# A streaming encoder trunk on eight cores: where the first tile's inputs and weights are queued, and where the sample's first steps stand in TensorE's order

## The chip, the cores and the metric

The kernel runs on the 8 cores of one Trainium2 chip, two dies of four cores. Each core runs the same program on its own data and doesn't talk to the others. The metric is the device time in microseconds of the slowest core, from launch to end, as the median of several runs.

## What is computed

One encoder layer. From x, two branches are made on the same RMS-normalised input, gated, merged, projected and added to x:

```python
h = _rmsnorm(x, norm_g)
a, g_a, u, v, g_b, r_a, r_b = jnp.split(h @ w_in, idx, axis=-1)
# branch A: trailing-window mean minus the token, per-group map, scale, gate
pa = einsum('blgc,gcd->blgd', _pool_mix(a, prev_pool, pos0), w_pool) * pool_scale
y_a = (silu(g_a) * pa) @ w_a
# branch B: layer-normalised v, mixed over 128 positions per channel group
v_hat = _layernorm(v, ln_g, ln_b)
y_b = (silu(g_b) * _spatial_gate(u, v_hat, w_s, b_s, chunk)) @ w_b
merged = sigmoid(r_a) * y_a + sigmoid(r_b) * y_b
y = _rmsnorm(x + merged @ w_o, final_g)
```

D_MODEL is 1024, the branches are 512 wide, w_in has 4608 columns. There are 4 prompts of 8192 positions and 32 samples of 64; the last 15 rows of `a` and the sample's `v_hat` are outputs too.

## The kernel before

Each core has half a prompt, 4096 positions in 8 tiles of 512, and 4 samples, one tile of 256 columns. The sample is tile 1, the first prompt tile is tile 0, and the rest follow as tiles 2 to 8. A tile has subtiles of 128 positions, named (tile, subtile); the 16 positions ahead of the core's half are a small block "h" (halo).

All weights stay in SBUF: Win (w_in, loaded as 18 double blocks of 256 columns, named by their first column: C_V, C_V + 256, C_GB, C_U and so on, each 1 MB in f32, cast to 0.5 MB of bf16 on its way), Wa, Wb, Wo. Casting loads, and in before the fourth x subtile, are issued from POOL (queue 0), plain ones from SyncE (queue 1).

A subtile goes this way. ACT squares x with a running sum (`square`); POOL makes the root of it in two small instructions (`prep`, through `root`: `L1153` and the power, `L1156`); DVE scales x by it and by norm_g (`scale`, `L862`, into tile xn); TensorE transposes it in eight pieces (`transposes`, `L399`); ACT or DVE copies the result from PSUM into hT (`evict`, `L672` on ACT, `L850` on DVE). The norm_g row comes by a small DMA and is spread over the partitions by two f32 matmuls with ones (`L536`), which DVE copies out (`L1015`). b_s is spread likewise (bs, `L540`).

Then TensorE makes v, 128 positions by 512 columns: `v_part(ti, s, h)` is half of it, 8 matmuls of 256 columns (`L409`). DVE takes mean and variance (`v_stats`, `L869` and `L871`), POOL makes the root and the negative mean (`L1153`, `L1156`, `L1169`), and ACT writes the normalised tile n (`v_apply`, `L680`; the first one, (0,0), is DVE's, `L1028`). `gb(ti, g)`, `u(ti, g)` and `a_ga(ti, g)` are groups of 128 columns over the whole tile, 8 matmuls each (`L421`, and `L439` for the sample's a with the halo); ACT applies SiLU to gb (`L693`), and DVE multiplies u into it (`gu`, `L878`). `z(ti, g)` mixes v over the positions (`L458`). `wsum` (`L569`) sums the mixing weights WT32, after a memset of their masked part (`L1036`), which waits for the consts' load. `fold(g)` (`L469`) multiplies w_pool into the columns of w_in for `a`, and ACT copies the product into Win (`L746`); `a_ga(1, g)` waits for `fold(g)`. `tails` (`L575`) does the same for the cached rows.

The program is written out by hand for each engine: nothing is scheduled by a planner. The order of the calls is the order of the engine, and semaphores tie the engines together. PSUM has 8 banks; `bank(...)` takes the next one (`turn[0]`), or the one given as `at=`, and waits until what it held was emptied. `fill(b, n)` issues n matmuls of 512 columns whose result nobody reads. The order around the change, tiles 0 and 1, is in `tensor_program`, `scalar_program`, `vector_program`, `pool_program` and `sync_program`, after their helper functions. In before, TensorE's order behind the opening is: v of the first tile, gb(0,0), gb(0,1), u(0,0), T(1,0), u(0,1), v(1,0), wsum, T(1,1), fold(0), tails, v(1,1), gb(1,0), gb(1,1), u(1,0), T(h), u(1,1), z(0,0), z(0,1), a_ga(1,0), fold(1), a_ga(0,0) and so on, where T is the transposes of a subtile.

From tile 2 on, a tile is: v, the out projection of the tile before, a_ga, gb, u and z, then eight steps of `merge_w` and `merge_y`. The change leaves that part alone.

Of the kernel before, what the change touches and what calls it, by code (L numbers as in the profile page):

```python
# [12 lines left out]
P = 128  # L13
# [38 lines left out]
def build_program(NT):  # L52
# [37 lines left out]
    with ExitStack() as st:  # L90
# [50 lines left out]
        for ti, t in enumerate(tiles):  # L141
            b = ti % 2
# [225 lines left out]
        def tensor_program(pe):  # L368
# [62 lines left out]
            def a_ga(ti, g):  # L431
# [12 lines left out]
                if ti == 1 and g == FIRST_G[0]:  # L444
                    turn[0] = 4
# [83 lines left out]
            for i in range(4):  # L529
                b = bank("warm", i, at=i)  # L530
                pe.matmul(out=b[:, 0:P], lhsT=ones[:, :], rhs=ones[:, :], start=True, stop=True)
            for h in range(2):
                b = bank("g%d" % h, at=4 + h)
# [27 lines left out]
            transposes((1, 0))  # L561
            u(0, 1)
            b = bank("v", 1, 0)
            pe.wait_ge(*hTd_sb[1, 0])
            v_part(1, 0, 0)
            v_part(1, 0, 1)
            b = bank("wsum", at=3)
            pe.wait_ge(*set_dve["WT0"])
            pe.matmul(out=b[:, :], lhsT=ones[:, :], rhs=WT32, start=True, stop=True).then_inc(*set_ps.inc("wsum"))  # L569
            transposes((1, 1), 0, 2)  # L570
            turn[0] = 4
            fold(0)
# [4 lines left out]
            b = bank("v", 1, 1)  # L577
            pe.wait_ge(*hTd_sb[1, 1])
            v_part(1, 1, 0)
            v_part(1, 1, 1)  # L580
            gb(1, 0)
            turn[0] = 2
            gb(1, 1)
            turn[0] = 4
            u(1, 0)
            transposes("h", 0, 6)
            u(1, 1)
            turn[0] = 3
# [67 lines left out]
        def scalar_program(act):  # L656
# [124 lines left out]
            v_apply(1, 0)  # L781
# [711 lines left out]
```

## Time and profile before

| | us |
|---|---|
| median of 3 runs | 801.86 (801.36 to 802.35) |
| the profiled execution | 802.55 |
| its span, slowest core (core 2) | 800.8 |
| spans of the 8 cores | 798.7 to 800.8 |

| engine | busy us | share |
|---|---|---|
| TensorE (PE) | 787.5 | 98% |
| weight loads (PEld) | 386.2 | 48% |
| VectorE (DVE) | 493.5 | 62% |
| ScalarE (ACT) | 273.9 | 34% |
| GpSimd (POOL) | 130.7 | 16% |

The span runs from the first to the last instruction of the slowest core; the 1.75 us between it and the execution's own time lie around it. The granted TensorE clock is given as a share of full speed. A matmul's own duration holds some 0.17 us of pipeline, so the pace of a row of matmuls is read from the chain, where one piece begins as the other ends. DMA transfers show up by their queue and by what waits for them.

### The profile page before, as it was taken

How to read it: one execution, taken by the hardware profiler on the slowest of the kernel's cores; microseconds unless marked ns; L12 is line 12 of the kernel's file. 1: busy time of each engine (PE TensorE's matmuls, PEld its weight loads, DVE VectorE, ACT ScalarE, POOL GpSimd, SP SyncE). 2: the span in 40 equal slices, each digit the busy share in tenths (PEclk: the TensorE clock that was granted, in tenths of full speed). 3: DMA queues.
4: the chain of work that ended last, by engine and by line, in shares of the span. 5: the costliest groups of instructions: out<-in, count | busy, mean ns of one | idle time of the engine just before them, and what ended most of it. 6: DMA issues, size and time to landing. Idle time of an engine off the chain costs nothing.

```text
span 800.8 us, 12727 instructions; the slowest of 8 cores (798.7 to 800.8 us)
## 1 busy us (share of the span) xinstructions
PE 787.5 (98%) x3940; PEld 386.2 (48%) x4007; DVE 493.5 (62%) x799; ACT 273.9 (34%) x464; POOL 130.7 (16%) x305
## 2 busy tenths in 40 slices
PE   8999999999999999999999999999999999999997
PEld 4765458444444444444444444444444444444443
DVE  4688447667555855476555855477545856477435
ACT  4453224343314343242414333342423333242222
POOL 5673202220102000210103000210103000220002
PEclk9999999999999999999999999999999999999999
DMA  8999874640131403150241403241141402344002
GB/s 181 202 149 173 183 152 93 245 158 2 39 120 73 139 10 72 78 176 36 28 132 52 158 1 70 90 159 52 27 133 53 158 2 53 105 107 157 1 0 114
DMA packets 50158, 78.72 MB, mean 98 GB/s; under 512 B 31888, under 2 KB 32016, under 8 KB 49837
## 3 DMA queue, kind: packets, MB, share of 16 engines
q1 hardware_dynamic: 44688, 60.83, 24.8%
q0 software_dynamic: 5296, 16.92, 12.6%
q8 instruction: 34, 0.56, 0.3%
q14 instruction: 31, 0.25, 0.1%
q10 hardware_dynamic: 109, 0.16, 0.1%
HBM read 66.93 MB, written 18.50 MB: 107 GB/s over the span
## 4 chain that ended last, share of the span: by engine, by line
PE 96%; DMA 2%; issue 1%; DVE 0%; POOL 0%; ACT 0%; DVEq 0%; POOLq 0%; ACTq 0%
PE ps L421 58%; PE ps L502 14%; PE ps L484 7%; PE ps L492 7%; PE ps L634 6%; PE ps L409 2%; DMA Win<-w_in 1%; PE ps L458 1%; PE ps L439 0%; DMA mg<-norm_g 0%; PE ps L399 0%; PE ps L469 0%; POOL stats L1182 0%; ACT junk L842 0%; DVE xr L986 0%
## 5 line engine op out<-in xcount | busy, mean ns | idle before, releaser
L421 PE MATMUL ps<-hT,Win 128*128 128x512 bf16 (+1 forms) x2221 | 478.7, 368 | 2.7
L421 PEld LDWEIGHTS ps<-hT,Win 128*128 128x128 bf16 x2272 | 221.1, 98 | 238.1
L959 DVE TENSOR_TENSOR SL<-ps,SL 128x512 f32<-128x512 f32 (+1 forms) x72 | 47.7, 662 | 141.4 <-PE ps L484 141.3
L1153 POOL TENSOR_SCALAR stats<-stats 128x1 f32<-128x1 f32 (+1 forms) x102 | 23.2, 228 | 598.3 <-ACT junk L664 278.0
L502 PE MATMUL ps<-Wo,mg 128*128 128x512 bf16 (+1 forms) x505 | 109.9, 376 | 0.8
L729 ACT ACTIVATE SL<-ps 128x512 f32<-128x512 f32 (+1 forms) x72 | 41.3, 573 | 146.2 <-PE ps L421 133.5
L502 PEld LDWEIGHTS ps<-Wo,mg 128*128 128x128 bf16 x520 | 50.9, 98 | 59.6
L979 DVE TENSOR_TENSOR xr<-ps,xr 128x512 f32<-128x512 f32 (+1 forms) x69 | 46.7, 681 | 44.8 <-PE ps L502 41.3
L484 PE MATMUL ps<-fa,Wa 128*128 128x512 bf16 x256 | 65.7, 379 | 0.0
L492 PE MATMUL ps<-s_bf,Wb 128*128 128x512 bf16 x255 | 65.6, 379 | 0.1
L732 ACT ACTIVATE SU<-ps 128x512 f32<-128x512 f32 (+1 forms) x72 | 41.3, 573 | 62.0 <-PE ps L421 61.9
L1156 POOL TENSOR_TENSOR stats<-stats,cols 128x1 f32<-128x1 f32 (+1 forms) x102 | 59.0, 578 | 15.8 <-POOL stats L1153 1.1
L740 ACT ACTIVATE junk<-xr 128x1024 bf16<-128x1024 f32 x33 | 34.9, 1057 | 74.1 <-DVE xr L979 74.1
L963 DVE TENSOR_TENSOR SU<-ps,SU 128x512 f32<-128x512 f32 (+1 forms) x72 | 47.6, 662 | 11.1 <-PE ps L492 11.0
L634 PE MATMUL ps<-Win,hT 128*128 128x512 bf16 x224 | 49.5, 379 | 0.0
L986 DVE SCALAR_TENSOR_TENSOR xr<-xr,stats,fg_row 128x1024 f32<-128x1024 f32 x33 | 42.2, 1278 | 11.6 <-POOL stats L1156 11.6
L970 DVE TENSOR_TENSOR mg<-SL,SU 128x512 bf16<-128x512 f32 x64 | 44.3, 693 | 6.6
L693 ACT ACTIVATE GB<-ps 128x512 f32<-128x512 f32 x32 | 19.1, 597 | 78.9 <-DVE s_bf L896 46.1
L680 ACT ACTIVATE n_buf<-ps,stats 128x512 bf16<-128x512 f32 x31 | 24.1, 776 | 57.5 <-POOL stats L1169 57.5
L862 DVE SCALAR_TENSOR_TENSOR xn<-xr,stats,g_row 128x1024 bf16<-128x1024 f32 x33 | 42.2, 1279 | 1.5 <-POOL stats L1156 1.2
L484 PEld LDWEIGHTS ps<-fa,Wa 128*128 128x128 bf16 x256 | 25.0, 98 | 30.2
L492 PEld LDWEIGHTS ps<-s_bf,Wb 128*128 128x128 bf16 x256 | 25.0, 98 | 30.2
(124 smaller groups left out, 551.8 us busy)
## 6 DMA issues: line engine op xcount, KB each, us to landing
xr<-xp SPq DMA_DIRECT2D x63, 512.0 KB, 8.1
yp<-xr SPq DMA_DIRECT2D x31, 512.0 KB, 2.7
Win<-w_in POOLq DMA_DIRECT2D x16, 512.0 KB, 14.6
Wo<-w_o POOLq DMA_DIRECT2D x2, 1024.0 KB, 13.4
Wa<-w_a POOLq DMA_DIRECT2D x4, 256.0 KB, 24.5
Wb<-w_b POOLq DMA_DIRECT2D x4, 256.0 KB, 26.3
xr<-xs SPq DMA_DIRECT2D x2, 512.0 KB, 7.0
ys<-xr SPq DMA_DIRECT2D x2, 512.0 KB, 3.2
```

Of the source, the lines that this page charges most:

```text
L421: ins = pe.matmul(out=b[:, 0:t.cols], lhsT=win_w(kc, c0), rhs=t.hT[:, kc, :], start=(kc == 0), stop=(kc == 7))
L484: ins = pe.matmul(out=b[:, 0:t.cols], lhsT=quarter(Wa, kc, j), rhs=t.fa[:, kc, :], start=(kc == 0), stop=(kc == 3))
L492: ins = pe.matmul(out=b[:, 0:t.cols], lhsT=quarter(Wb, kc, j), rhs=t.s[:, kc, :], start=(kc == 0), stop=(kc == 3))
L502: ins = pe.matmul(out=b[:, 0:hi - lo], lhsT=t.mg[:, kc, s * P:(s + 1) * P], rhs=Wo[:, half, kc, lo - half * 512:hi - half * 512], start=(k ...
L634: ins = pe.matmul(out=b[:, :], lhsT=tiles[ti].hT[:, kc, s * P:(s + 1) * P], rhs=Win[:, C_V // P:C_V // P + 4, kc, :], start=(kc == 0), sto ...
L862: dve.scalar_tensor_tensor(out=xn[m % 2][0:n, :], in0=buf[0:n, :], scalar=scol(0, m, 3, 2)[0:n, :], in1=g_row[0:n, :], op0=ALU.mult, op1=A ...
L959: dve.tensor_tensor(out=sa, in0=bank_of["ya", ti, j][:, 0:n], in1=sa, op=ALU.mult).then_inc(*ma_sb.inc((ti, j)))
L963: dve.tensor_tensor(out=sbt, in0=bank_of["yb", ti, j][:, 0:n], in1=sbt, op=ALU.mult).then_inc(*mb_sb.inc((ti, j)))
L970: dve.tensor_tensor(out=t.mg[:, j, :], in0=sa, in1=sbt, op=ALU.add).then_inc(*mg_sb.inc((ti, j)))
L979: dve.tensor_tensor(out=part, in0=bank_of["o", ti, s, h][:, 0:hi - lo], in1=part, op=ALU.add).then_inc(*res_sb.inc((ti, s, h)))
L986: dve.scalar_tensor_tensor(out=buf[:, :], in0=buf[:, :], scalar=scol(112, out_no[ti, s], 3, 2), in1=fg_row[:, :], op0=ALU.mult, op1=ALU.mu ...
L1156: pool.tensor_tensor(out=rs[0:n, :], in0=tt[0:n, :], in1=neghalf[0:n, :], op=ALU.pow).then_inc(*rs_sig.inc(key))
```

## The change

On SyncE: the fourth x subtile of the first tile, (0,3), is loaded there behind the other three, no longer on POOL's queue.

On POOL: the first load of Win is asked for behind the root of (0,0), no longer at once when norm_g is there. Then come C_V + 256, root (0,1), C_GB, roots (0,2) and (0,3), the sample's first subtile, C_U, the sample's second. Behind that, v_stats(0,2) goes ahead of prep (1,0), the load of WiT 1 ahead of prep (1,1), and prep("h") from ahead of v_stats(1,0) to behind v_stats(1,1).

On TensorE: 3 instead of 4 small f32 matmuls ahead, 6 + 4 + 2 fills instead of 1 + 2, bs behind the second transposes, other banks; T(0,3) ahead of the second halves of v, v(0,3)'s first half ahead of v(0,2)'s second. Then T(1,1) right behind v(1,0), and wsum, v(1,1), gb(1,0), gb(1,1), u(1,0), u(1,1), T(h), fold(0), tails, z(0,0), z(0,1), a_ga(1,0).

On ACT: square(0,3) ahead of the first evictions; v_apply(0,1), (0,2) and (0,3) ahead of gb(0,0); fold(0) and tails behind the sample's gb, v_apply and the halo's eviction. On DVE: the first tile's four scales in a row; gu(0,0) ahead of evict(1,0); v_stats(1,1) right behind v_stats(1,0); scale("h") between gu(1,0) and gu(1,1).

```diff
             pe.wait_ge(*set_dve["ones"])
-            for i in range(4):
-                b = bank("warm", i, at=i)
+            for i in range(3):
+                b = bank("warm", i, at=5 + i)
...
-            transposes((0, 0), 1, 6)
-            transposes((0, 1), 2, 7)
-            for s in range(4):
-                bank("v", 0, s, at=s)
+            transposes((0, 0), 6, 1)
+            transposes((0, 1), 4, 2)
+            for s, at in enumerate((5, 0, 6, 7)):
+                bank("v", 0, s, at=at)
+            fill(bank_of["v", 0, 3], 2)
+            b = bank("bs", at=3)
             pe.wait_ge(*bs_in[0])
...
             v_part(0, 0, 0)
-            transposes((0, 2), 0, 6)
+            transposes((0, 2), 0, 1)
             v_part(0, 1, 0)
             v_part(0, 2, 0)
+            transposes((0, 3), 0, 4)
             v_part(0, 0, 1)
-            transposes((0, 3), 0, 7)
             v_part(0, 1, 1)
+            v_part(0, 3, 0)
             v_part(0, 2, 1)
-            v_part(0, 3, 0)
             v_part(0, 3, 1)
...
+            b = bank("v", 1, 1, at=7)
+            pe.wait_ge(*hTd_sb[1, 1])
+            v_part(1, 1, 0)
+            v_part(1, 1, 1)
+            turn[0] = 1
+            gb(1, 0)
+            gb(1, 1)
             turn[0] = 4
+            u(1, 0)
+            u(1, 1)
+            transposes("h", 0, 0)
+            turn[0] = 1
             fold(0)
...
@@ scalar_program
             square((0, 2))
+            square((0, 3))
             evict((0, 0))
             evict((0, 1))
-            square((0, 3))
             evict((0, 3))
+            v_apply(0, 1)
             square((1, 0))
-            v_apply(0, 1)
+            v_apply(0, 2)
+            v_apply(0, 3)
             gb(0, 0)
             gb(0, 1)
             square((1, 1))
-            v_apply(0, 2)
-            v_apply(0, 3)
+            v_apply(1, 0)
             square("h")
...
@@ vector_program
             scale((1, 0))
+            gu(0, 0)
             evict((1, 0))
-            gu(0, 0)
+            scale((1, 1))
+            gu(0, 1)
             dve.wait_ge(*cons_in[0])
             dve.memset(WT32v[64:128, :, 0:64], 0.0).then_inc(*set_dve.inc("WT0"))
-            scale((1, 1))
-            gu(0, 1)
             evict((1, 1))
             v_stats(1, 0)
-            scale("h")
+            v_stats(1, 1)
...
-            v_stats(1, 1)
             gu(1, 0)
+            scale("h")
             gu(1, 1)
@@ pool_program
             pool.wait_ge(*set_dve["neghalf"])
-            pool.wait_ge(*grow_in[0])
+            prep((0, 0))
             load_win(C_V)
-            load(xbuf(("p", 0, 3))[:, :], xp_d[3 * P:4 * P, :], x3_in)
             load_win(C_V + 256)
+            prep((0, 1))
             load_win(C_GB)
+            prep((0, 2))
+            prep((0, 3))
             load(xbuf(("p", 1, 0))[:, :], xs_d[0:P, :], xs_in[0])
-            prep((0, 0))
             load_win(C_U)
-            prep((0, 1))
             load(xs1, xs_d[P:2 * P, :], xs_in[1])
-            prep((0, 2))
...
-            prep("h")
             v_stats(1, 0)
             load_wit(2)
             load_win(C_GB + 256)
             v_stats(1, 1)
+            prep("h")
@@ sync_program
             for s in range(3):
                 load_x(("p", 0, s))
+            sp.dma_start(out=xbuf(("p", 0, 3))[:, :], in_=xp_d[3 * P:4 * P, :]).then_inc(*x3_in.inc(0))
```

How the change moves instructions, at the places on which the prediction rests. TensorE, from the transposes of (1,1) (the first row) to the sample's first a (`L439`); `L469` is fold, `L575` tails, `L458` z, the 128x16 transposes are the halo's. Before:

```order
L399 MATMUL ps<-identb,xn 128x128 x8
L469 MATMUL ps<-Wo,mg 128x128 x8
L575 MATMUL ps<-Wo 128x64 x4
L409 MATMUL ps<-Win,hT 128x256 x16
L421 MATMUL ps<-hT,Win 128x256 x24
L399 MATMUL ps<-identb,xn 128x16 x8
L421 MATMUL ps<-hT,Win 128x256 x8
L458 MATMUL ps<-WTp,n_buf 128x128 x8
L439 MATMUL ps<-hT,Win 128x272 x8
```

TensorE, the same stretch in the change, where wsum is `L572` and tails `L588`:

```order
L399 MATMUL ps<-identb,xn 128x128 x8
L572 MATMUL ps<-mg,ones 128x512
L409 MATMUL ps<-Win,hT 128x256 x16
L421 MATMUL ps<-hT,Win 128x256 x32
L399 MATMUL ps<-identb,xn 128x16 x8
L469 MATMUL ps<-Wo,mg 128x128 x8
L588 MATMUL ps<-Wo 128x64 x4
L458 MATMUL ps<-WTp,n_buf 128x128 x8
L439 MATMUL ps<-hT,Win 128x272 x8
```

fold(0) and tails moved from ahead of v(1,1) to between T(h) and z, and T(h) from ahead of the last u to behind it.

POOL, from the root of (1,1) on: the 16x1 rows are prep("h"), the three rows that end in `L1169` (`L1166` in the change) a v_stats. Before:

```order
L1135 DMA Win<-w_in 128x2048
L1153 TENSOR_SCALAR stats<-stats 16x1
L1156 TENSOR_TENSOR stats<-stats,cols 16x1
L1153 TENSOR_SCALAR stats<-stats 128x1
L1156 TENSOR_TENSOR stats<-stats,cols 128x1
L1169 TENSOR_SCALAR stats<-stats 128x1
L1135 DMA fg_row<-w_in_a_t 128x1024
L1135 DMA Win<-w_in 128x2048
```

POOL in the change, the last rows ahead of the three loads of Win:

```order
L1132 DMA fg_row<-w_in_a_t 128x1024
L1132 DMA Win<-w_in 128x2048
L1150 TENSOR_SCALAR stats<-stats 128x1
L1153 TENSOR_TENSOR stats<-stats,cols 128x1
L1166 TENSOR_SCALAR stats<-stats 128x1
L1150 TENSOR_SCALAR stats<-stats 16x1
L1153 TENSOR_TENSOR stats<-stats,cols 16x1
L1132 DMA Win<-w_in 128x2048 x3
```

prep("h") stood ahead of both statistics of the sample and now stands behind both.

ACT, from the first evictions of hT (`L672`, `L669` in the change) to the second subtile of the sample (square of Wo), where `L680` (`L677`) is v_apply and `L693` (`L690`) gb. Before:

```order
L664 ACTIVATE junk,stats<-xr 128x1024
L672 ACTIVATE hT<-ps 128x8x128
L664 ACTIVATE junk,stats<-xr 128x1024
L680 ACTIVATE n_buf<-ps,stats 128x512
L693 ACTIVATE GB<-ps 128x512 x2
L664 ACTIVATE junk,stats<-Wo 128x1024
L680 ACTIVATE n_buf<-ps,stats 128x512 x2
```

ACT in the change:

```order
L669 ACTIVATE hT<-ps 128x8x128 x3
L677 ACTIVATE n_buf<-ps,stats 128x512
L661 ACTIVATE junk,stats<-xr 128x1024
L677 ACTIVATE n_buf<-ps,stats 128x512 x2
L690 ACTIVATE GB<-ps 128x512 x2
L661 ACTIVATE junk,stats<-Wo 128x1024
```

The two v_apply that stood behind gb and the square now stand ahead of both.

## Rows read from the trace of the kernel before

**Rows 1.** The page, busy time: engine, us, share of the span, instructions.
```profile
PE 787.5 (98%) x3940; PEld 386.2 (48%) x4007; DVE 493.5 (62%) x799; ACT 273.9 (34%) x464; POOL 130.7 (16%) x305
```

**Rows 2.** Span and granted clock of the slowest core.
```profile
core 2: 800.8 us, clock 0.999
```

**Rows 3.** Waits of TensorE, core 2, whole span: us in total, times, longest.
```profile
PE ps L409 <- DMA Win<-w_in: 0.6, 1, 0.6
...
PE ps L409 <- DVE hT L850: 0.4, 1, 0.4
```

**Rows 4.** Chain that ended last, first 36 us: start us, us, what.
```profile
5.34 9.35 DMA Win<-w_in
...
14.82 1.87 PE ps L409 x8
...
17.54 3.01 PE ps L409 x24
20.55 0.45 PE ps L399 x8
21.00 3.49 PE ps L409 x32
...
24.54 5.13 PE ps L421 x23
...
30.12 1.73 PE ps L421 x8
...
33.59 0.86 PE ps L569 x2
```

**Rows 5.** DVE in order of time: start us, us, line, operation [idle before it].
```profile
13.96 1.28 DVE L862 SCALAR_TENSOR_TENSOR xn<-xr,stats,g_row 128x1024 bf16<-128x1024 f32 x1 [0.93 <-POOL stats L1156]
17.65 0.69 DVE L850 COPY hT<-ps 128x1024 bf16<-128x1024 bf16 x1 [2.41 <-PE ps L399]
...
20.66 0.70 DVE L869 BATCH_NORM_STATS2 stats<-ps 128x6 f32<-128x512 f32 x1 [0.92 <-PE ps L409]
21.46 0.18 DVE L871 BATCH_NORM_AGGREGATE stats<-stats 128x2 f32<-128x6 f32 x1
...
26.26 1.28 DVE L862 SCALAR_TENSOR_TENSOR xn<-xr,stats,g_row 128x1024 bf16<-128x1024 f32 x1
...
30.83 0.68 DVE L878 TENSOR_TENSOR GB<-ps,GB 128x512 f32<-128x512 f32 x1
```

**Rows 6.** POOL in order of time, same columns.
```profile
13.23 0.56 POOL L1156 TENSOR_TENSOR stats<-stats,cols 128x1 f32<-128x1 f32 x1
...
26.39 1.56 POOL L1156 TENSOR_TENSOR stats<-stats,cols 128x1 f32<-128x1 f32 x1
...
41.00 0.18 POOL L1153 TENSOR_SCALAR stats<-stats 128x1 f32<-128x1 f32 x1 [0.39 <-DVE stats L871]
...
42.06 0.27 POOL L1169 TENSOR_SCALAR stats<-stats 128x1 f32<-128x1 f32 x1 [0.18 <-POOL stats L1156]
```

**Rows 7.** ACT in order of time, same columns.
```profile
6.12 1.06 ACT L664 ACTIVATE junk<-xr 128x1024 bf16<-128x1024 f32 x1 [2.67 <-DMA xr<-xp]
...
16.07 1.06 ACT L664 ACTIVATE junk<-xr 128x1024 bf16<-128x1024 f32 x1 [0.76 <-DMA xr<-xp]
...
26.32 0.60 ACT L693 ACTIVATE GB<-ps 128x512 f32<-128x512 f32 x1 [0.72 <-PE ps L421]
...
28.54 1.05 ACT L664 ACTIVATE junk<-Wo 128x1024 bf16<-128x1024 f32 x1
...
30.68 0.78 ACT L680 ACTIVATE n_buf<-ps,stats 128x512 bf16<-128x512 f32 x1 [0.34 <-POOL stats L1169]
...
35.22 1.08 ACT L746 ACTIVATE Win<-ps 128x512 bf16<-128x512 f32 x2 [0.74 <-PE ps L469]
```

**Rows 8.** DMA queues from 7 to 8 us: packets, MB, share of 16 engines.
```profile
q1 hardware_dynamic: 91, 0.33, 115.4%
q0 software_dynamic: 1, 0.00, 4.2%
```

More of the change, by code:

```diff
@@ L528, in tensor_program @@
             pe.wait_ge(*set_dve["ones"])
-            for i in range(4):
-                b = bank("warm", i, at=i)
+            for i in range(3):
+                b = bank("warm", i, at=5 + i)
                 pe.matmul(out=b[:, 0:P], lhsT=ones[:, :], rhs=ones[:, :], start=True, stop=True)
             for h in range(2):
-                b = bank("g%d" % h, at=4 + h)
+                b = bank("g%d" % h, at=3 + h)
                 if h == 0:
@@ L560, in tensor_program @@
             u(0, 0)
-            transposes((1, 0))
+            transposes((1, 0), 0, 5)
+            turn[0] = 4
             u(0, 1)
-            b = bank("v", 1, 0)
+            b = bank("v", 1, 0, at=6)
             pe.wait_ge(*hTd_sb[1, 0])
@@ L566, in tensor_program @@
             v_part(1, 0, 1)
+            transposes((1, 1), 0, 0)
             b = bank("wsum", at=3)
@@ L569, in tensor_program @@
             pe.matmul(out=b[:, :], lhsT=ones[:, :], rhs=WT32, start=True, stop=True).then_inc(*set_ps.inc("wsum"))
-            transposes((1, 1), 0, 2)
+            b = bank("v", 1, 1, at=7)
+            pe.wait_ge(*hTd_sb[1, 1])
+            v_part(1, 1, 0)
+            v_part(1, 1, 1)
+            turn[0] = 1
+            gb(1, 0)
+            gb(1, 1)
             turn[0] = 4
+            u(1, 0)
+            u(1, 1)
+            transposes("h", 0, 0)
+            turn[0] = 1
             fold(0)
@@ L576, in tensor_program @@
             ins.then_inc(*set_ps.inc("tails"))
[L577 to L588, printed above, removed]
             z(0, 0)
+            z(0, 1)
             turn[0] = 0
-            z(0, 1)
-            turn[0] = 2
             a_ga(1, 0)
-            turn[0] = 5
             fold(1)
-            turn[0] = 3
             a_ga(0, 0)
-            turn[0] = 0
             z(1, 0)
@@ L773, in scalar_program @@
             square((1, 1))
-            v_apply(0, 2)
-            v_apply(0, 3)
+            v_apply(1, 0)
             square("h")
+            act.wait_ge(*xn_sb[0, 1])
+            gb(1, 0)
+            gb(1, 1)
+            v_apply(1, 1)
+            evict("h")
             fold(0)
@@ L780, in scalar_program @@
                            func=AF.Copy).then_inc(*set_act.inc("tails"))
-            v_apply(1, 0)
-            act.wait_ge(*xn_sb[0, 1])
-            gb(1, 0)
-            evict("h")
-            gb(1, 1)
-            v_apply(1, 1)
             act.wait_ge(*xn_sb[0, 2])
@@ L1018, in vector_program @@
             scale((0, 0))
+            scale((0, 1))
+            scale((0, 2))
+            scale((0, 3))
+            evict((0, 2))
             dve.wait_ge(*set_ps["bs"])
             dve.tensor_copy(out=B2.rearrange("p g i -> p (g i)"), in_=bank_of["bs",][:, :]).then_inc(*b2_sb.inc("bs"))
-            scale((0, 1))
-            scale((0, 2))
-            evict((0, 2))
-            scale((0, 3))
             v_stats(0, 0)
@@ L1229, in pool_program @@
             load(xhalo, xh_d[:, :], halo_in)
-            prep((0, 3))
             v_stats(0, 0)
             v_stats(0, 1)
+            v_stats(0, 2)
             prep((1, 0))
-            v_stats(0, 2)
+            v_stats(0, 3)
             load_win(C_GA)
-            v_stats(0, 3)
+            load_wit(1)
             prep((1, 1))
-            load_wit(1)
             load_wit(3)
             load_win(C_GA + 256)
-            prep("h")
             v_stats(1, 0)
```

7 lines of the change are left out of this document (2 added, 5 removed).

## The prediction, made before the change was run

> **What bounds the kernel now.** I read the page first: TensorE is busy for 787.5 of 800.8 us [rows 1]. Then the cores: core 2 is the slowest [rows 2]. Then the waits of TensorE over the whole span of core 2: once the first v part runs it stands still once, for 0.4 us [rows 3]. So the end is a sum: the moment at which the work in a row begins, and all the matmuls behind it. Whatever the change does to time, it does in the first 45 us, as a moved start, a slower clock, or a new wait; nothing later can give a wait back, as there is no idle time to absorb it. The chain gives the pace: eight 128x256 matmuls (one v part) take 0.87 us (3.49 over 4), eight 128x512 (one group of gb or u) 1.73, eight transposes 0.45, a v of 16 matmuls twice 0.87, wsum 0.86 [rows 4]. The first v part took 1.87, and the next three 3.01: The first part's pace is half, the other rows' full: of the two levels, 1.2 and 2.4 GHz, TensorE had the lower until about 18.3 us, although the granted clock reads 0.999 for the core [rows 2]. So the v phase of the first tile, worth 8 x 0.87 + 2 x 0.45 = 7.9 us, took 9.7 (14.82 to 24.54).
>
> I measure from g, the start of gb(0,0): 24.5 us on core 2 now.
>
> **The opening.** Two limits set the new g.
>
> (a) Weights. In before, queue 0 (POOL's) moves one packet between 7 and 8 us, while queue 1 (SyncE's) moves 0.33 MB [rows 8], although POOL had asked for the first Win block at 5.34. So POOL's queue hardly moves before SyncE's is done. With the fourth x sub on SyncE's queue, the block lands after it: about where that sub landed before, which is where the square waited for it, 16.0 [rows 7]. Then g = 16.0 + 7.9 = 23.9 at the full clock. The block is asked for at some 8.3 instead of 5.34: square(0,0) starts at 6.12 and takes 1.2 [rows 7], the root some 0.9. That costs nothing here, as queue 1 (now 4 x 0.5 MB) is not done by then.
>
> (b) Roots and scales. scale(0,2) runs 13.96 to 15.24 [rows 5], and its place is not changed. The root (0,3) takes some 0.7 more (POOL's power 0.56 and a hand-over, 13.79 to 13.96, [rows 5, 6]), scale(0,3) runs 16.0 to 17.3, and only behind it DVE copies the transposes of (0,2), 0.69 [rows 5], to 18.1. v(0,2)'s first half, one transpose group and five more parts follow: 6 x 0.87 + 0.45 = 5.7, so g = 23.9 again.
>
> I take 23.9, a gain of **0.6 us**. The 12 fills bring the clock up before v starts. They lie ahead of the block's landing: at half pace 12 x 0.43 = 5.2 us (twice 1.73 / 8 each), with two transpose groups and bs 7.8 us, which fill 8.4 to 16.2; at full pace they leave TensorE idle, which costs nothing.
>
> **Behind g: v(1,0).** A hand-over between engines costs 0.15 here, between two dependent instructions of one engine 0.10 to 0.15. v(0,2)'s statistics (0.70 and 0.18, [rows 5]) end at g + 1.1, behind the first n tile on DVE. POOL's three small instructions (0.18, 0.56, 0.27, [rows 6]) end at 2.6, root(1,0) at 3.7, and scale(1,0) runs 3.9 to 5.2. Now the power of v_stats(0,3) comes, at 4.1. The row of before shows what happens: scale(1,0) ran 26.26 to 27.54, and POOL's power, begun at 26.39, took 1.56 where the free one takes 0.56 [rows 5, 6]. So it ends at 5.6, and v_nm(0,3) at 6.0. In before that was harmless: gb(0,0) and gb(0,1) stood on ACT ahead of v_apply(0,3). Now they stand **behind** it: v_apply(0,3) 6.1 to 6.9 (0.78), gb(0,0) 6.9 to 7.4 (0.60, [rows 7]), gu(0,0) 7.5 to 8.2, and evict(1,0), now behind gu(0,0) on DVE, 8.1 to 8.8. TensorE has done gb, gb, u, transposes, u at 3 x 1.73 + 0.1 + 0.45 + 1.73 = 7.5, and v(1,0) starts at 8.9: **1.4 idle**.
>
> **T(1,1) and wsum.** square(1,1) follows gb(0,1) on ACT: 7.8 to 9.0 [rows 7]. Root to 10.1, scale(1,1) 10.2 to 11.5, T(1,1) at 11.65. TensorE is free at 8.9 + 1.75 = 10.65: **1.0 idle**. gu(0,1) and the memset of WT32 follow scale(1,1) on DVE, so wsum starts at 12.5 instead of 12.1: **0.4**. v(1,1) runs from 13.4 to 15.1; without waits it would start at 10.4.
>
> **T(h).** In before prep("h") and scale("h") were done ahead of v_stats(1,1). Now prep("h") is POOL's next after v_stats(1,1), so the halo's transposes hang on v(1,1). Let v(1,1) end at e. The bank is full for DVE at e + 0.27; statistics to 1.25; POOL's three to 2.75; root("h") to 3.75; scale("h"), 1.28, to 5.2; T(h) at e + 5.3. TensorE has between them only four 256-column groups, 4 x 0.87 = 3.5. **1.8 idle.** The cover (a transposed halo in hand) is gone, and nothing else stands behind v(1,1) to take its place.
>
> **fold(0) and a(1,0).** ACT starts 0.5 after the first fold matmul and needs 1.08 for both halves [rows 7], so a(1,0) may start 1.65 after it. Between them stand fold 0.45, tails 0.2, z 0.45, that is 1.1: **0.5 idle**. Before, fold(0) stood 7 us ahead of a(1,0).
>
> Rules and rows: the hold on POOL is 1.0 us of the chain (1.56 against 0.56). The Trainium skill (SBUF — State Buffer, "SBUF: two separate sides") says that VectorE and GpSimd share a port pair, which whichever starts first keeps for its whole instruction. By the rows POOL starts 0.13 to 0.25 later than DVE and loses; if POOL came first, by that rule scale(1,0) would wait instead, and the sum would be 1.0 less.
>
> **Sum.** 1.4 + 1.0 + 0.4 + 1.8 + 0.5 = 5.1 us of new waits; the old 0.4 goes [rows 3]; the opening gives 0.6: **+4.1**. Everything else moved (tails, fold, the 16-row scale, bs behind the fills, one small matmul less) has the same work on engines with idle time; banks change hands in other numbers, but each was emptied by ACT or DVE a group or more earlier. The profiled execution took 802.55 (span 800.8 and 1.75 around it); 802.55 + 4.1 = 806.65. It stands 0.7 above the median of the three runs, 801.86, and I take that off: **806.0**. Unknowns: the hand-overs (some 20, each 0.05 to 0.17) and the hold give -1.6 to +0.3; DVE's casts (tile WTp and WTs) may hold POOL in root("h"), up to 1.0 more; so 804.4 to 807.4 for this case.
>
> **Rivals.**
> - *The first block lands later.* In before it took 9.35 us from the asking (5.34 to 14.69, [rows 4]). If that runs from the asking, asked at 8.3 it lands at 17.7, g = 25.7, 1.8 more: 807.8. For it: that row alone. Against it: queue 0 moved only once queue 1 was nearly done [rows 8]. Chance 0.13.
> - *The clock isn't won.* If the fills, broken by transposes and by a gap ahead of v, leave TensorE at 1.2 GHz, the v phase takes 9.7 as now [rows 4]: g = 25.7, 807.8. Chance 0.05.
> - *Only the halo's wait is real.* If gb(0,0) and the squares come early enough on ACT, which needs v_nm(0,3) 2.8 us sooner, 1.8 + 0.5 - 0.4 - 0.6 = +1.3 is left: 803.2, within 0.2% of before. For it: ACT is idle for most of that stretch. Against it: ACT's order is fixed. Chance 0.10.
> - *Faster.* The weights land as now (14.7), the clock is full, and the halo's chain is hidden. It decides where the chain from v(1,1) to T(h) is shorter than the 3.5 us of groups in between. Then g is 22.7, and 1.8 + 0.4 = 2.2 is won: 799.7. Against it: limit (b), and 5.3 us of single durations that the rows show. Chance 0.06.
> - *The hold doesn't occur.* If POOL's power for v_stats(0,3) takes its free 0.56 instead of 1.56 [rows 6], the chain to v(1,0) and T(1,1) is 1.0 shorter: 805.0, inside the forecast's range. It needs POOL's start ahead of DVE's, and it comes 0.2 later by the steps above. Chance 0.08.
>
> **How the numbers follow.** Forecast 0.58, rivals 0.13, 0.05, 0.10, 0.06, 0.08. 0.2% of 801.86 is 1.6 us, about what a measurement can tell from no change. Slower: 0.58 + 0.13 + 0.05 + 0.08 = 0.84; same 0.10; faster 0.06. The range leaves out the faster case, part of the 803.2 and the far end of the late block: 803.0 to 808.2.
>
> **What would show it.** In the changed profile: v parts of 0.87 from the first on; g at 23.9 or a little less on the slowest core; waits of TensorE for DVE's hT ahead of v(1,0), for xn ahead of T(1,1) and, near 1.8 us, ahead of the 16-column transposes, and for ACT's Win ahead of a(1,0). I'd be wrong if the waits behind g came to under 2 us together.

## The result, and the profile after

The changed kernel takes **811.41 us** (median, 810.86 to 812.77) against 801.76 of the kernel before in the same runs: ratio 1.0119, 95% interval 1.0105 to 1.0132. It is 9.65 us slower. 806.0 was forecast, and 811.4 lies above the range of 803.0 to 808.2: right in sign, wrong in size by 5.4 us. Of every kernel here a few executions run with the clock of a die lowered and many per cent longer; they are left out of all medians, ratios and counts. Spans by core in the profiled execution (810.93), in place of [rows 2]:

```profile
core 0: 805.9 us, clock 1.000
core 1: 806.1 us, clock 1.000
core 2: 805.7 us, clock 0.998
core 3: 804.4 us, clock 1.000
core 4: 804.4 us, clock 0.998
core 5: 806.7 us, clock 0.998
core 6: 809.2 us, clock 0.996
core 7: 805.8 us, clock 1.000
```

In before the eight spans lie within 2.1 us; here within 4.8. The forecast corresponds to a span of 804.3 (806.0 less the 1.75 around it), the end of its range to 806.5. Six of the eight cores lie between these, one at 806.7, and the slowest, which sets the time, at 809.2. The page's busy times, for [rows 1]:

```profile
PE 790.8 (98%) x3947; PEld 387.2 (48%) x4014; DVE 492.3 (61%) x799; ACT 273.4 (34%) x464; POOL 129.3 (16%) x304
```

TensorE is busy 3.3 us longer than in [rows 1]. That alone proves nothing: the change has nine fills more, and the busy time differs as much between cores of one profile (787.5 on core 2 of before, 791.7 on its core 0). Waits of TensorE on core 6, for [rows 3]:

```profile
PE ps L399 <- DVE xn L859: 3.7, 4, 2.1
PE ps L409 <- DMA Win<-w_in: 2.8, 1, 2.8
...
PE ps L409 <- DVE hT L847: 1.3, 1, 1.3
PE ps L572 <- DVE mg L1035: 0.4, 1, 0.4
```

and TensorE in order of time there (start, length, operation, idle time before it), for [rows 4]:

```profile
9.26 1.06 PE L399 MATMUL ps<-identb,xn 128*128 128x128 bf16 x8
...
12.89 1.12 PE L547 MATMUL ps<-Wo,ones 1*128 1x512 f32 x2
16.85 1.66 PE L409 MATMUL ps<-Win,hT 128*128 128x256 bf16 x8 [2.85 <-DMA Win<-w_in]
18.31 1.06 PE L399 MATMUL ps<-identb,xn 128*128 128x128 bf16 x8
...
21.57 0.61 PE L399 MATMUL ps<-identb,xn 128*128 128x128 bf16 x8
...
26.60 5.13 PE L421 MATMUL ps<-hT,Win 128*128 128x512 bf16 x23
...
35.52 1.91 PE L409 MATMUL ps<-Win,hT 128*128 128x256 bf16 x16 [1.27 <-DVE hT L847]
38.17 0.61 PE L399 MATMUL ps<-identb,xn 128*128 128x128 bf16 x8 [0.74 <-DVE xn L859]
39.15 1.10 PE L572 MATMUL ps<-mg,ones 128*128 128x512 f32 x2 [0.38 <-DVE mg L1035]
...
47.54 0.34 PE L399 MATMUL ps<-identb,xn 16*128 16x16 bf16 x8 [2.06 <-DVE xn L859]
...
48.91 1.04 PE L458 MATMUL ps<-WTp,n_buf 128*128 128x128 bf16 x8
49.79 1.78 PE L439 MATMUL ps<-hT,Win 128*128 128x272 bf16 x8
```

Read it from g, the start of gb(0,0), at 26.60. v(1,0) starts at g + 8.92, T(1,1) at 11.57, wsum at 12.55, T(h) at 20.94; the forecast had 8.9, 11.65, 12.5 and 20.4. **The waits behind g are near what was priced, all but the last.** What isn't: g itself, and pace. Eight transposes took 1.06 at 18.31 and 0.61 at 21.57; the same z and a groups on core 0, whose clock stayed full, are

```profile
46.16 0.61 PE L458 MATMUL ps<-WTp,n_buf 128*128 128x128 bf16 x8
47.10 1.09 PE L439 MATMUL ps<-hT,Win 128*128 128x272 bf16 x8 [0.33 <-ACT Win L743]
```

against 1.04 and 1.78 on core 6. TensorE in stretches of 2 us on core 6 (busy, granted clock, DMA share, GB/s):

```profile
14.00:16.00 2.00, 0.01 (x1) 1.00 0.91 139
16.00:18.00 2.00, 1.15 (x7) 0.77 1.06 166
18.00:20.00 2.00, 2.00 (x15) 0.50 1.01 160
20.00:22.00 2.00, 2.00 (x22) 0.87 1.06 256
...
46.00:48.00 2.00, 0.46 (x10) 0.95 1.08 170
48.00:50.00 2.00, 2.00 (x22) 0.50 0.97 159
```

Twice the granted clock went to 0.50, that is from 2.4 to 1.2 GHz, each time in or right behind a wait: 2.85 us for V's first block, 2.06 for the halo. In before's trace it doesn't fall between the first v and the kernel's tail. (Ahead of a first fall this figure reads 1.00 even at half pace, as for the transposes at 9.26; so it shows falls, and the first rise has to be read from durations.)

On the seven other cores the span less g is 781.8 to 782.1, in before 776.1 to 776.7 on all eight: behind g the change costs some 5.6 us at full clock, and these seven spans differ almost by g alone (22.4 to 24.8). One wait moves without changing that sum. The load of u's block of Win, C_U, is asked for at 14.4 to 15.4 instead of 6.9 to 9.2, behind the root of (0,3), and on core 2 it lands at 29.5, where before has it at 25.2 to 26.9:

```profile
29.72 1.89 PE L421 MATMUL ps<-hT,Win 128*128 128x512 bf16 x8 [2.26 <-DMA Win<-w_in]
```

There this wait takes the place of those ahead of T(1,0), v(1,0) and T(1,1). The prediction had no term for it.

The runs list a mean clock for every core; of the 32 spans in four executions of the changed kernel:

| mean granted clock | cores | mean span, us |
|---|---|---|
| 1.000 | 6 | 805.1 |
| 0.998 | 8 | 806.1 |
| 0.996 | 10 | 807.2 |
| 0.994 | 5 | 808.7 |
| 0.992 | 3 | 810.3 |

In the 58 executions of before run beside the experiments, one core of 464 is below 0.998 (0.997); here 18 of 32 are, and the slowest core of each execution is at 0.996 or less.

### The profile page after: what moved, and what is told of

Same layout as the page of the kernel before. It is cut to its first block, busy times and chain, and to the rows that moved or that the text cites. A ratio compares the mean times of both kernels' runs of the same rounds, so it can differ in the third digit from the quotient of the medians.

```text
span 809.2 us, 12740 instructions; the slowest of 8 cores (804.4 to 809.2 us)
## 1 busy us (share of the span) xinstructions
PE 790.8 (98%) x3947; PEld 387.2 (48%) x4014; DVE 492.3 (61%) x799; ACT 273.4 (34%) x464; POOL 129.3 (16%) x304
## 4 chain that ended last, share of the span: by engine, by line
PE 93%; DMA 2%; issue 2%; POOL 1%; DVE 1%; ACT 1%; POOLq 0%; DVEq 0%; ACTq 0%
PE ps L421 56%; PE ps L502 14%; PE ps L484 7%; PE ps L492 7%; PE ps L631 6%; DMA Win<-w_in 1%; PE ps L458 1%; POOL stats L1153 1%; PE ps L409 1%; PE ps L439 1%; DMA xr<-xp 1%; PE ps L469 0%; ACT junk L661 0%; DVE stats L866 0%; POOL stats L1150 0%
## 5 line engine op out<-in xcount | busy, mean ns | idle before, releaser
L1150 POOL TENSOR_SCALAR stats<-stats 128x1 f32<-128x1 f32 (+1 forms) x102 | 21.3, 209 | 610.5 <-ACT junk L661 285.6
L1153 POOL TENSOR_TENSOR stats<-stats,cols 128x1 f32<-128x1 f32 (+1 forms) x102 | 59.7, 585 | 15.4 <-POOL stats L1150 0.4
L677 ACT ACTIVATE n_buf<-ps,stats 128x512 bf16<-128x512 f32 x31 | 24.1, 777 | 64.3 <-POOL stats L1166 64.3
L690 ACT ACTIVATE GB<-ps 128x512 f32<-128x512 f32 x32 | 19.0, 597 | 76.8 <-DVE s_bf L893 46.4
L875 DVE TENSOR_TENSOR GB<-ps,GB 128x512 f32<-128x512 f32 x32 | 22.1, 689 | 29.3 <-PE ps L421 25.4
## 6 DMA issues: line engine op xcount, KB each, us to landing
Wo<-w_o POOLq DMA_DIRECT2D x2, 1024.0 KB, 12.2
Wb<-w_b POOLq DMA_DIRECT2D x4, 256.0 KB, 22.4
```

The costliest lines, as they stand in the source:

```text
L1153: pool.tensor_tensor(out=rs[0:n, :], in0=tt[0:n, :], in1=neghalf[0:n, :], op=ALU.pow).then_inc(*rs_sig.inc(key))
```

## The experiments

Each ratio is to the kernel before, timed beside the run. "Clock lost" counts the cores, over all executions, with a mean granted clock below 0.998.

| run | median us | ratio to before (95%) | clock lost |
|---|---|---|---|
| the change | 811.4 | 1.0119 (1.0105 to 1.0132) | 18 of 32 |
| its opening alone | 805.4 | 1.0040 (1.0027 to 1.0053) | 14 of 32 |
| its later order alone | 808.4 | 1.0078 (1.0065 to 1.0091) | 17 of 40 |
| halo early | 808.2 | 1.0080 (1.0068 to 1.0093) | 16 of 40 |
| fills in both waits | 809.0 | 1.0085 (1.0072 to 1.0097) | 0 of 40 |
| fills ahead of T(h) only | 810.8 | 1.0106 (1.0093 to 1.0119) | 12 of 32 |
| fills ahead of V only | 810.3 | 1.0105 (1.0091 to 1.0119) | 21 of 32 |
| V asked at once | 812.6 | 1.0134 (1.0117 to 1.0152) | 13 of 24 |
| the same, ACT's old opening | 810.5 | 1.0105 (1.0089 to 1.0120) | 17 of 32 |
| gb ahead of v_apply | 809.5 | 1.0093 (1.0080 to 1.0106) | 22 of 32 |
| before, with 12 fills | 801.9 | 0.9999 (0.9990 to 1.0008) | 0 of 80 |
| x3 back on POOL | 815.4 | 1.0166 (1.0152 to 1.0180) | 27 of 32 |
| fold(0) ahead of T(h) | 811.4 | 1.0114 (1.0099 to 1.0130) | 23 of 32 |
| old opening, two places mended | 804.0 | 1.0027 (1.0017 to 1.0036) | 1 of 80 |
| opening alone, with fills | 803.6 | 1.0022 (1.0012 to 1.0032) | 0 of 72 |
| later order alone, with fills | 807.4 | 1.0065 (1.0052 to 1.0078) | 0 of 40 |
| halo's root ahead of two loads | 811.9 | 1.0127 (1.0110 to 1.0145) | 23 of 32 |

An interval is about 1 us to each side, so a difference of 0.6 between two runs can't be told from none. The kernel before has 802.0 to 802.2 beside most of these runs.

### The two halves

The first takes the change's opening and before's order behind it, the second the reverse.

> The kernel before with the new opening alone (the fourth x sub on SyncE's queue, the V blocks asked for behind the first root, 12 fills, the root and the scale of the fourth sub ahead of the first v_stats); everything behind the first gb(0,0) in the old order, so the waits behind the start of gb are the old 0.4 us. Theory A (order: the waits behind gb(0,0) are the loss): the start of gb(0,0) moves from 22.0 to 24.5 us to 22.4 to 24.8, the time stays within 1 us of the kernel before (801 to 803). Theory B (late weights and clock: TensorE waits 2 to 2.9 us for the V block, and on the cores where the granted clock falls to half in or behind that wait the v phase takes 2 us more): one or more cores start gb(0,0) at 26 to 26.6 us and the time is 803 to 805, 0.2 to 0.4% above. If it is below 801.5, the full clock of the v phase is won on the slowest core, and both are wrong.

> The changed kernel with the opening of the kernel before (weights asked for at once, x3 on GpSimd's queue, 3 fills), and the new order behind the first gb(0,0). Theory A (order): five new waits behind gb(0,0), 4.9 us together less the old 0.4, so 801.8 + 4.5 = 806.3. Theory C (clock behind waits): the 2 us wait ahead of the halo's transposes lets the granted clock fall to half on some cores, 1.2 to 1.7 us more on those: 807 to 808.5, with a mean clock of the slowest core below 0.998 and v-phase pace as before. Theory B (the whole miss sits in the opening): not above 806.5.

Measured: 805.43 and 808.37, +3.4 and +6.4; the sum, 9.8, is about the change's 9.65. In the opening's run five cores waited 2.4 to 2.9 us for V, which landed at 16.3 to 17.1, and on four of them (0, 1, 2, 7) the clock fell; they started gb(0,0) at 26.1 to 27.3. In the later order's run the 2.05 stands on all cores and the clock fell behind it on six. Theory B's description of the opening came true, its time 0.4 above the range given; theory C's came true behind it, in the range. Theory A alone did not stand, and neither did the theory that the whole miss sits in the opening.

### Fills in the waits

```diff
+            fill(bank_of["v", 0, 3], 8)
             v_part(0, 0, 0)
...
-            transposes("h", 0, 0)
+            transposes("h", 8, 0)
```

> The changed kernel with 8 fills (matmuls whose result nobody reads) behind bs, in the wait for the V block, and 8 fills ahead of the halo's transposes, in the wait for its scaled rows. Nothing else starts earlier for it. Theory A and lateness alone: no gain, 811.4, or up to 0.5 worse where a fill runs over the moment it waits for. Theory C (the clock falls behind idle stretches of 2 us and more): the waits stay idle in name only, the clock stays at full pace on more cores, and the time falls by 1.2 to 3.5 us, to 808 to 810.

Measured: 809.04, 2.4 less, although 16 matmuls were added and nothing that TensorE waits for comes sooner. Core 6 of this run, again the slowest (807.2), same stretches:

```profile
16.00:18.00 2.00, 0.95 (x10) 1.00 1.03 164
18.00:20.00 2.00, 1.93 (x22) 1.00 0.98 160
20.00:22.00 2.00, 2.00 (x25) 1.00 0.99 236
...
48.00:50.00 2.00, 1.67 (x16) 1.00 1.00 164
```

Its V block landed at 16.9, later than the 16.7 of the change, and TensorE still idled 1.2 us for it: the lateness is there and the clock loss is gone. That is the clean test of theory C.

Each place by itself, ahead of T(h) and then ahead of V:

> The changed kernel with the 8 fills ahead of the halo's transposes alone, none in the wait for the V block. Theory C (each idle stretch of 2 us and more costs its own clock falls): part of the 2.4 us that both sets of fills gave together; the core spans at granted clock 0.992 go, some at 0.994 to 0.996 stay, time 809.5 to 810.5. If the falls came from the wait for V alone, 811.4 as the changed kernel; if from the halo's wait alone, 809.0 as with both sets.

> The changed kernel with 8 fills behind bs, in the wait for the V block, and none ahead of the halo's transposes: the other half of the two sets. In the traces so far every core whose granted clock fell to half in the opening had waited 1.6 us or more for that block. Theory C: no fall in the opening; the falls at the halo's transposes stay (about 1.3 to 1.7 us on some cores): clock not below 0.996, time 809.5 to 810.8. If only the opening's falls reach the slowest core, 809.0, the value with both sets.

Measured: 810.79 and 810.25, 0.6 and 1.2 less; together they gave 2.4. The metric is the slowest of eight cores, so mending one place leaves cores that fall at the other. With fills ahead of V all falls in the profile stand at T(h) (six cores); with fills at T(h) all stand in the opening (three). The 0.6 by itself is within the intervals, and its time is 0.3 above theory C's range.

And on each half by itself:

> The kernel before with the new opening alone, as in the run of that name (805.4), and 8 fills behind bs in the wait for the V block; 8 matmuls more and nothing earlier. Theory C (the 3.4 us that the opening costs are clock, not lateness): the cores that had 0.994 to 0.997 come back to 0.998 and above, spans 799.5 to 800.8, time 801.3 to 802.6, that is 2.8 to 4.1 us less. Theory B (the block's lateness itself costs): 804.5 to 805.5.

> The old opening with the new order behind it, as in the run of that name (808.5), and 8 fills ahead of the halo's transposes. Theory C: the cores at 0.996 come to 0.998 and above; what is left is the order's own waits, which the cores at full clock showed as 804.7 of span: 806.3 to 806.8, 4.5 to 5.0 above the kernel before, the sum that I predicted for it. Theory A (the 6.5 us are waits alone): 808.0 to 808.8.

Measured: 803.62 (1.8 less) and 807.39 (1.0 less), and no core below 0.998 in either. Neither theory's figure was met in either run. For the opening half of its 3.4 us is clock, and +1.6 stays. Core 5 shows it: V at 16.7, gb(0,0) at 24.9, at full clock. The order's own waits are +5.4 at full clock, more than the 4.5 to 5.0 expected. 1.6 + 5.4 = 7.0, and the change with both sets of fills measured 7.0.

### The halo's chain

```diff
@@ pool_program
+            prep("h")
             v_stats(1, 0)
...
             v_stats(1, 1)
-            prep("h")
@@ vector_program
             v_stats(1, 0)
+            scale("h")
             v_stats(1, 1)
...
             gu(1, 0)
-            scale("h")
```

(on ACT, square("h") ahead of v_apply(1,0)).

> The changed kernel with the halo's square ahead of v_apply(1,0) on ScalarE, its root ahead of v_stats(1,0) on GpSimd and its scale between v_stats(1,0) and v_stats(1,1) on VectorE: the halo's transposes no longer hang on v(1,1). Theory A: the wait of 2.05 us goes, unless v(1,1) and a later group pay for the inserted scale (1.3 us of VectorE): 811.4 - 2 = 809.4. Theory C (that wait also drops the clock to half for 3.4 us on some cores, the slowest among them): 811.4 - 2.0 - 1.2 to 1.7 = 807.7 to 808.2, and the slow rows behind the transposes (1.0 us for eight 128x256 where 0.6 is full pace) are gone.

Measured: 808.21, at the end of theory C's range. A 1.03 wait for ACT's Win now stands ahead of a(1,0), so of the 2.38 at T(h) and a(1,0) 1.35 were won; by the span less g, 780.1 to 780.5 now, it is 1.6. The rest of the 3.2, 1.6 to 1.8, goes with the clock: the falls at T(h) are gone from the profile, and no core is below 0.996, where the change had 0.992.

> The changed kernel with fold(0) ahead of the halo's transposes on TensorE and on ScalarE, in the wait of 2.05 us for their scaled rows. By my steps: the wait ahead of them becomes 2.05 - 0.45 = 1.6, and the 0.33 for ScalarE's Win ahead of a(1,0) goes: 0.8 us less. Theory C: a wait broken into a shorter one also lets the clock fall less often, 0 to 1.7 more: 809.0 to 810.6. Rival: evict of the halo's transposes, now behind fold's two, is late for the fold or tails that need it: no gain, 811.4.

Measured: 811.43, no gain: the rival's time, but not for its reason. The step behaved (wait 1.60 on all cores, none ahead of a(1,0)), but the clock fell behind that wait on four cores, and in the opening on six, two of them for 6.8 us. The slowest core of each execution had a clock of 0.992 to 0.994, and what was saved at full clock (its fastest core 803.3, the change's 804.1) didn't reach the slowest.

T(h) came 0.5 later than forecast. In the change's trace of core 6, POOL and DVE at that point:

```profile
42.27 0.60 POOL L1132 DMA_DIRECT2D fg_row<-w_in_a_t  x1
42.88 0.71 POOL L1132 DMA_DIRECT2D Win<-w_in  x1
43.66 0.18 POOL L1150 TENSOR_SCALAR stats<-stats 128x1 f32<-128x1 f32 x1
```
```profile
42.90 0.18 DVE L868 BATCH_NORM_AGGREGATE stats<-stats 128x2 f32<-128x6 f32 x1
...
46.12 1.27 DVE L859 SCALAR_TENSOR_TENSOR xn<-Wo,stats,g_row 16x1024 bf16<-16x1024 f32 x1 [0.63 <-POOL stats L1153]
```

The statistics are there at 43.08, and POOL is issuing two loads until 43.59. Moved behind the root:

```diff
             v_stats(1, 0)
-            load_wit(2)
-            load_win(C_GB + 256)
             v_stats(1, 1)
             prep("h")
+            load_wit(2)
+            load_win(C_GB + 256)
```

> The changed kernel with the two loads (load_wit(2) and the second block of C_GB) behind the halo's root on GpSimd instead of ahead of v_stats(1,1). In the changed trace they are issued from 42.27 to 43.59 (0.60 and 0.71 us) on core 6, VectorE's aggregate for v(1,1) ends at 43.08, and GpSimd begins 43.66. If they hold the chain to the halo's transposes, it begins 0.45 to 0.5 earlier and TensorE's wait there falls from 2.05 to 1.55 to 1.6; the time by 0.5 and a little for fewer clock falls: 809.5 to 811. If something else holds it (VectorE's casts and merges, which would now lie over GpSimd's power), the wait stays at 2.05 or grows, the time 811.4.

Measured: 811.89. The wait is 1.71 on all cores, 0.34 shorter, a little less than expected; the time doesn't show it, for core 6 had waited 3.8 us for V, and the clock still fell at the halo on four cores.

### ScalarE's order

```diff
             square((1, 0))
-            v_apply(0, 2)
-            v_apply(0, 3)
             gb(0, 0)
             gb(0, 1)
             square((1, 1))
+            v_apply(0, 2)
+            v_apply(0, 3)
```

> The changed kernel with gb(0,0), gb(0,1) and square(1,1) ahead of v_apply(0,2) and v_apply(0,3) on ScalarE, as they stood before. By my steps behind g the wait for v(1,0)'s hT (1.26 us in the trace) goes or shrinks to 0.3, and the squares of (1,1) come 1 to 1.5 us earlier, so of the 0.74 ahead of its transposes nothing or 0.3 is left: 1.3 to 1.9 us less, 809.5 to 810.1. Rival: with v_apply(0,3) 1.6 us later the rows of the first tile are late for another group, or VectorE's scale(1,0) still holds: 811.4 as the changed kernel.

Measured: 809.54, 1.9 less. The 1.26 ahead of v(1,0) went and 0.74 ahead of T(1,1) became 0.52. The chain that held it, in the change's trace of core 6 (DVE's scale(1,0), then POOL's power for v_stats(0,3)):

```profile
30.49 1.28 DVE L859 SCALAR_TENSOR_TENSOR xn<-xr,stats,g_row 128x1024 bf16<-128x1024 f32 x1 [1.73 <-POOL stats L1153]
```
```profile
29.77 0.55 POOL L1153 TENSOR_TENSOR stats<-stats,cols 128x1 f32<-128x1 f32 x1
...
30.75 1.44 POOL L1153 TENSOR_TENSOR stats<-stats,cols 128x1 f32<-128x1 f32 x1
```

The power took 0.55 alone and 1.44 beside the scale, as [rows 5, 6] had it; the rival without the hold is out. The rule of the Trainium skill that the prediction cited (SBUF — State Buffer, "SBUF: two separate sides") fits: DVE started 0.26 earlier and POOL's instruction ended 0.42 after DVE's.

### When V lands

> The changed kernel with both blocks of V asked for as soon as norm_g is there (about 3.5 us) instead of behind the first root; the fourth x sub stays on SyncE's queue. Theory Q (the block lands when SyncE's four subs are through, my limit (a)): it lands where it does in the changed kernel, 14.0 to 16.7, and nothing is won. Theory L (a block takes its time from the asking, my rival): asked at 3.5 instead of 6.7 to 8.1 it lands at 13 to 14, the wait of TensorE for it (0 to 2.9 us by core) goes, the start of gb(0,0) is set by the scale of the fourth sub, and the time falls by 1.5 to 3 us, to 808.4 to 810, with fewer cores below 0.998.

> The changed kernel with the fourth x sub back on GpSimd's queue, between the two halves of V, both still asked for behind the first root. Theory Q (the sub's place on SyncE's queue makes V late): V lands when SyncE's three subs are through, 12.5 to 14.7 as before, and the wait for it goes; but the sub now lands behind V's first half, 14 to 16, and its scale sets the start of gb(0,0): 808.5 to 810.5. Theory L (a block takes some 7 to 9 us from the asking): V lands where it does in the changed kernel, 14.0 to 16.7, the fourth sub lands later than that, 15.5 to 18, and the time is 811.5 to 814, with as many clock falls.

Measured: 812.6 and 815.4. Both theories missed the time in both runs, since neither looked at ScalarE. Asked at 3.1 to 3.8, V lands at 13.7 to 15.2; but both queues now move at once and the fourth x sub lands at 12.6 to 15.0 instead of 10.4 to 11.8. With the sub on POOL's queue V lands at 12.5 to 16.1 and the sub at 13.8 to 17.5. The changed order on ACT has square(0,3) ahead of the first eviction. Waits of TensorE on core 7, x3 on POOL:

```profile
PE ps L409 <- ACT hT L669: 5.6, 1, 5.6
```

and ACT on core 7 with V asked at once:

```profile
15.18 1.06 ACT L661 ACTIVATE junk<-xr 128x1024 bf16<-128x1024 f32 x1 [4.18 <-DMA xr<-xp]
...
16.23 1.92 ACT L669 ACTIVATE hT<-ps 128x1024 bf16<-128x1024 bf16 x2
```

The square stands at the head of ACT's queue until the sub is there, and two finished transposes wait behind it. So the two moves belong together: with that ACT order the sub must be early, and the early sub makes V late. The check, V asked at once and ACT's opening in the old order:

> V asked for at norm_g's arrival, the fourth x sub on SyncE's queue (812.6 in the run of that name), and ScalarE's opening in the old order: the evictions of the first two subs' transposes ahead of square(0,3). Theory E (there the fourth sub landed at 13 to 15, as both queues moved at once, and square(0,3), which waits for it, held the eviction of hT, for which TensorE waited 1.6 to 3.4 us): that wait goes, TensorE waits for V itself, to 14 to 15.2, 0.2 to 1.5 us less than the changed kernel's wait, few clock falls in the opening: 808.5 to 810.5. Rival (the weights, not ScalarE, held TensorE there): 812 to 813 again.

Measured: 810.45, 2.2 less than with ACT's new order, and no wait for ACT's hT is left; theory E holds. On six of the eight cores a wait of 0.8 to 1.8 us for DVE's hT now stands in the v phase instead: DVE too has a scale that needs the late sub, scale(0,3), ahead of an eviction, evict(0,2).

For the weights' timing neither simple theory holds. Core 6 of the change: V asked at 7.62, in flight 9.10 us; between 9 and 10 us the queues moved

```profile
q1 hardware_dynamic: 86, 0.30, 79.9%
q0 software_dynamic: 11, 0.05, 49.4%
```

and q1 was done by about 11. In before, [rows 8], q0 began at 7.2 to 8.9 and V landed at 12.6 to 14.7; in the change q0 begins at 9.0 to 10.1 and V lands at 14.0 to 16.7. But with V asked at once q0 begins at 8.2 to 9.5, while q1 goes on until 12.2 to 12.4; core 6 of that run between 10 and 11 us:

```profile
q0 software_dynamic: 35, 0.14, 87.0%
q1 hardware_dynamic: 26, 0.08, 30.1%
```

So q0 doesn't wait for q1 to be done, as limit (a) had it. What sets its start stays open. In the change the landing came 5 to 7 us behind it, on the slow cores later than the old landing of the sub that I took for it.

### Fills alone, and the parts put together

> The kernel before with 6, 4 and 2 fills ahead of the transposes of the first two subs and of v, instead of 1 and 2; all else as before (weights asked for at once). Theory A by its clock term: the first v parts run at 0.87 instead of 1.87 and 1.0 us, up to 1.8 us less, unless the fills (5.2 us at half pace) run over the landing of the block (12.5 to 14.7): start of gb(0,0) 21.5 to 23.5, time 800.3 to 802. Rival: with TensorE at full clock earlier a pause in the v phase now lets the clock fall as in the changed kernel: 802.5 to 804.

Measured: 801.93, no difference. By the pace of the fills and v parts the clock is full from 11.8 to 14.7 on (12.8 to 18.2 in before), and the v parts run at full pace. Two things take it back. V's first block is there at 12.4 to 13.8, but the fills run until v starts, at 13.8 to 15.2 (12.6 to 14.8 in before). And on four of the eight cores TensorE then waits for the **second** V block, 0.5 to 1.4 us; core 1:

```profile
PE ps L409 <- DMA Win<-w_in: 1.4, 1, 1.4
```

It lands at 17.2 to 18.5. gb(0,0) starts at 23.1 in the mean of the cores, against 23.2 in before. The half pace of v in before cost less than it seemed: what brings the full pace starts v later, or v runs into the weights.

> The kernel with the old opening and the new order behind it, and in that order the two undone places together: gb(0,0), gb(0,1), square(1,1) ahead of v_apply(0,2) and (0,3), and the halo's square, root and scale ahead of those of v(1,1). If the parts add up as the runs so far (old opening and new order 808.5; the halo's place worth 3.2, ScalarE's order 1.9), it comes to 803.4 to 804.2, with no wait of 2 us left and no core below 0.998 for it; what is left over the kernel before is the waits ahead of T(1,1), wsum and v(1,1). If the parts overlap, it stays above 805.

Measured: 804.0. The parts add up, no wait is longer than 1.2 us behind the opening, and one core of 80 lost clock. With before's opening and two steps of its order back, some 2 us of the loss are left. No version tried beats the kernel before.

## Why the prediction was wrong

At full clock the two halves and the whole agree (7.0), so the miss can be put down term by term.

| term | forecast | measured | from |
|---|---|---|---|
| opening | -0.6 | +1.6 | opening alone, with fills |
| waits behind g, less the old one | +4.7 | +5.4 | later order alone, with fills |
| clock lost behind waits | 0 | +2.4 | the change without and with fills |
| sum | +4.1 | +9.4 (the change itself: +9.65) | |

The opening and the clock are missed by 2.2 and 2.4 us, the waits by 0.7.

**The clock: the first step that failed.** The prediction said of the time ahead of V that fills at full pace "leave TensorE idle, which costs nothing", and priced the halo's wait at its length. Both waits let the granted clock fall to half on some cores, and the work behind them then cost more: on core 6, V's first part to gb(0,0) took 9.75 us where core 5 took 8.1. The Trainium skill (TensorE: Matmul & The Clock Gate, "HAM oscillation — how this bites in real kernels") describes this for a kernel that waits for a transfer between bursts of matmuls: the clock drops in the wait, and the next burst starts cold. The trace agrees with the mechanism, and here shorter waits were enough on some cores, 2.06 and 2.85 us, where that page's kernel waits some 3 to 5. I had used the clock only as a gain to be won by fills. The rival "the clock isn't won" was near it but looked at the wrong moment: the clock was won (from 10.3 us on core 6, by the pace of its fills) and then lost again.

**The slowest core.** The sum was made for core 2 of before. Which core falls changes from run to run, and with 18 of 32 falling, the metric takes the worst draw. Between the change and the run with both sets of fills the mean span differs by 0.9 us (807.0 and 806.1), the slowest core's by 2.7 (809.9 and 807.2).

**The opening: the second step that failed.** V was taken to land at 16.0 and v to take 7.9: g = 23.9, a gain of 0.6 on core 2's 24.5. V lands at up to 16.7 in the change (17.1 in the opening's run), and V's first part to gb(0,0) takes 8.1 to 8.3 at full clock, so slow cores start gb(0,0) at 24.8 to 25.2, later than the 24.5 of before instead of 0.6 earlier. The rival of the late block (17.7) had half of this, and limit (a) itself, that POOL's queue hardly moves before SyncE's is done, fell with V asked at once. The gain was also read off the wrong core: 24.5 is the latest start in before, and seven of the eight start ahead of 23.9 (22.0 to 23.7). And that execution lay 0.7 above before's median, which the sum took off again at its end. In the run of the opening alone with fills gb(0,0) starts at 24.0 in the mean of the cores, against 23.2 in before, and four cores then wait 0.25 to 0.71 for u's block of Win, which before's profile doesn't show; together 1.1 us in the mean. Part of the later starts is that run's own: on four cores V is there, and the fills run until v starts, at 15.1 to 15.7. The rest isn't placed.

**Behind g.** v(1,0) 1.4 forecast, 1.27 measured; T(1,1) 1.0 and 0.74; wsum 0.4 and 0.38; T(h) 1.8 and 2.06; a(1,0) 0.5 and 0.33 (core 0); not forecast, 0.18 ahead of T(1,0). The measured ones begin at a matmul's modelled end, some 0.17 behind the point where the next would have started in a row (a group of 256 columns is listed with 1.04, and the next starts 0.87 later); with that for each, v(1,0), T(1,1) and a(1,0) come out within 0.1 and wsum within 0.15, and the six together, less the old wait, are 5.4 of the 5.6 by which the span less g grew. For T(h) the step left out the two loads on POOL, 0.34 of the 0.5 by the run that moves them. DVE's casts didn't hold POOL there: its power for the halo took 0.54.

**What held.** That the kernel gets slower; the order made on ACT as the cause ahead of v(1,0) (its undoing gave 1.9); the hold on POOL; the halo's missing cover; that z and fold(0) can't hide ACT's copy.

## What to carry to other kernels

On a kernel whose TensorE never stands still, price a new wait at its length plus the clock that may be lost behind it, and take the price on the slowest of all cores, not on the one profiled. A wait for something late can be filled with matmuls nobody reads: that alone took 2.4 us off here in two places, and 0.6 to 1.8 in one, with nothing arriving sooner. Where an in-order engine's instruction waits for a transfer, everything finished behind it waits too, so an order and the queue of that transfer must be moved together.

## What the runs showed of the hardware

- The granted clock went from 1.0 to 0.50 at the end of idle stretches of 1.1 to 5.6 us, or within them, on some cores and not on others with the same wait (2.05 us ahead of T(h): six cores of eight in one profile, one in another). With x3 on POOL, waits of up to 5.6 us left core 7 at half clock for 10 us.
- 16 extra matmuls in the waits made the kernel 2.4 us faster.
- Both queues moved packets in the same microsecond: asking for V 4 us earlier moved its landing by some 1 us and the x sub's, on the other queue, by 2 to 3 us the other way.
- A load of 0.5 MB from POOL's queue asked for at 3.1 to 3.8 us first moved packets at 8.2 to 9.5, with SyncE's queue busy until 12.2 to 12.4.
- GpSimd's power took 0.55 us alone and 1.44 when it began 0.26 behind VectorE's scale of 1.28.
